# Five small reorderings in a two-block transformer kernel on one core: low parts ahead of residual sums, exponentials turned a step later, a product moved from GpSimd to VectorE, and output stores moved behind the last loads

**Profiler page.** How to read it: one execution, slowest core, us unless ns; L and a number is a source line. 1 busy time by engine, 2 the same in 40 slices (tenths; PEclk the granted TensorE clock), 3 DMA queues, 4 the chain that set the end, 5 groups by cost and what they waited for, 6 DMA issues and landing times.

```text
span 2223.6 us, 26735 instructions
## 1 busy us (share of the span) xinstructions
PE 2198.4 (99%) x10264; PEld 1819.5 (82%) x10264; DVE 1486.5 (67%) x1907; ACT 1040.2 (47%) x1358; POOL 99.8 (4%) x80
## 2 busy tenths in 40 slices
PE   7999999999999999999999999999999999999999
PEld 5878778878887778888888888888888888888887
DVE  7989778778876989656675555655555555454554
ACT  5545355443444455545464555445444444344442
POOL 0000000000000000000021100001000000000000
PEclk9999999999999999999999999999999999999999
DMA  9998578888886769645456554566666666666664
GB/s 358 380 339 318 167 264 293 314 280 292 293 306 233 291 240 359 227 126 178 161 172 218 151 190 143 178 190 181 189 190 189 189 190 188 191 187 190 190 189 142
DMA packets 140146, 504.02 MB, mean 227 GB/s; under 512 B 15697, under 2 KB 16241, under 8 KB 139249
## 3 DMA queue, kind: packets, MB, share of 16 engines
q1 hardware_dynamic: 139664, 502.09, 68.0%
q10 hardware_dynamic: 354, 0.22, 0.0%
HBM read 500.13 MB, written 2.11 MB: 226 GB/s over the span
## 4 chain that ended last, share of the span: by engine, by line
PE 89%; DVE 5%; DMA 3%; ACT 2%; issue 1%; SPq 0%; POOL 0%; DVEq 0%; ACTq 0%
PE ps L1099 73%; PE ps L1125 7%; PE ps L1191 3%; PE ps L1139 2%; DMA raw<-in_ret_in 2%; DVE wlo L1700 1%; DVE raw L1707 1%; DVE arena L1934 1%; DVE x L1942 1%; DMA arena<-in_ret_in 1%; ACT whi L1374 0%; PE ps L1292 0%; PE ps L1270 0%; PE ps L1269 0%; PE ps L1218 0%
## 5 line engine op out<-in xcount | busy, mean ns | idle before, releaser
L1700 DVE TENSOR_TENSOR wlo<-raw,whi 128x1024 fp32r<-128x1024 f32 (+1 forms) x711 | 867.4, 1226 | 565.6 <-ACT whi L1374 562.8
L1374 ACT ACTIVATE whi<-raw 128x1024 fp32r<-128x1024 f32 (+1 forms) x711 | 740.0, 1045 | 807.0 <-PE ps L1099 632.3
L1099 PE MATMUL ps<-whi,ahi 128*128 128x512 f32 x2466 | 781.2, 396 | 4.1 <-ACT arena L1493 3.5
L1099 PE MATMUL ps<-wlo,ahi 128*128 128x512 f32 x2466 | 765.6, 390 | 2.6 <-DVE wlo L1700 2.4
L1099 PE MATMUL ps<-whi,alo 128*128 128x512 f32 x2466 | 765.3, 390 | 0.0
L1099 PEld LDWEIGHTS ps<-wlo,ahi 128*128 128x128 f32 x2466 | 462.7, 188 | 103.2 <-DVE wlo L1700 5.3
L1099 PEld LDWEIGHTS ps<-whi,alo 128*128 128x128 f32 x2466 | 463.1, 188 | 97.4
L1099 PEld LDWEIGHTS ps<-whi,ahi 128*128 128x128 f32 x2466 | 453.7, 188 | 96.1 <-issue 4.2
L1707 DVE SCALAR_TENSOR_TENSOR raw<-raw,arena 128x1024 f32<-128x1024 f32 x184 | 223.9, 1219 | 1.0 <-DMA raw<-in_ada_t 1.0
L1125 PE MATMUL ps<-whi,ahi 128*128 128x512 f32 x254 | 99.5, 392 | 0.0
L1125 PE MATMUL ps<-wlo,ahi 128*128 128x512 f32 x254 | 98.9, 389 | 0.0
(11 more groups left out here) (224 smaller groups left out, 1331.1 us busy)
## 6 DMA issues: line engine op xcount, KB each, us to landing
raw<-in_mlp SPq DMA_DIRECT2D x256, 512.0 KB, 4.0
raw<-in_ret_in SPq DMA_DIRECT2D x188, 512.0 KB, 5.0
raw<-in_ada_t SPq DMA_DIRECT2D x184, 512.0 KB, 5.1
raw<-in_in SPq DMA_DIRECT2D x80, 512.0 KB, 4.4
raw<-in_ret_out SPq DMA_DIRECT2D x64, 512.0 KB, 5.1
raw<-in_mla_in SPq DMA_DIRECT2D x48, 512.0 KB, 4.8
raw<-in_mla_out SPq DMA_DIRECT2D x32, 512.0 KB, 4.0
raw<-in_out SPq DMA_DIRECT2D x32, 512.0 KB, 3.6
```

Of the source, the lines that this page charges most:

```text
L1099: mm = e.matmul(acc_[:, :], (ahi, alo, ahi)[m][:, slot, kb, tb * P:(tb + 1) * P], parts[m][:, chunk(n)], start=first and m == 0, stop=False)
L1374: e.activation(high(i)[:, 0:ncol], raw_of(n)[:, 0:ncol], ACT.Copy).then_inc(*s_hi.up(i))
L1700: e.tensor_tensor(low(i)[:, 0:ncol], raw_of(n)[:, 0:ncol], high(i)[:, 0:ncol].bitcast(F32), ALU.subtract).then_inc(*s_lo.up(i))
```

**Timings so far.**

| what | value |
|---|---|
| time, median of 3 | 2223.76 us (2223.07 to 2224.45) |
| the profiled execution | 2225.3 us, its span 2223.6 us |
| PE busy | 2198.4 us, 99% |
| VectorE (DVE) busy | 1486.5 us, 67% |
| ScalarE (ACT) busy | 1040.2 us, 47% |
| GpSimd (POOL) busy | 99.8 us, 4% |
| DMA, mean over the span | 227 GB/s |
| granted TensorE clock | 0.9 or more of full speed in all 40 slices |

**Computes.**

```python
def first_block(x, c, ...):
    c_act = jax.nn.silu(c)
    for i in range(DEPTH):                      # 2
        shift, scale, gate = split(c_act @ ada_w[i] + ada_b[i], 3)
        h = rmsnorm(x, norm_g[i]) * (1.0 + scale) + shift
        y = retention_branch(h, ...) if i == 0 else mla_branch(h, ...)
        x = x + gate * y
    return rmsnorm(x, final_norm_g)

def second_block(x, ...):
    p = rms_norm(x, attn_norm) @ w_in
    ...                                          # gating, convolution, dilated attention
    x = x + concatenate([y_a, y_b, y_c]) @ w_out
    h = rms_norm(x, mlp_norm)
    return x + square(relu(h @ w_mlp_in)) @ w_mlp_out
```

**Patch.**

- In `residual`, for layer 0, the splits of coming weight blocks are put into the order ahead of the last two sums.
- In the last quarter of the retention layer, one empty step lies between a norm and its gate, and one fewer ahead of the turns (the number of steps up to the turns stays).
- In the second half of the attention layer, the exponentials of the second quad are turned (transposed) one step later, and its values too.
- The product of `x` with the final norm's row (`xf`) is done by VectorE behind each pair of turned rows, not by GpSimd.
- The stores of the second to last product come as side jobs of the last one, behind four empty steps; the last sum and its store are cut into two of 256 columns.

```diff
@@ residual
                     adds.append((tb, n))
+            if layer == 0:
+                pump(ahead(at["used"]))
             while adds:
                 add()
@@ retention
-            side += [lambda h=h, p=p: ret_norm(p, h), lambda h=h, p=p: do("ret_gate", p, h)]
+            side += [lambda h=h, p=p: ret_norm(p, h)] + [None] * (p == 3 and h == 1) + [lambda h=h, p=p: do("ret_gate", p, h)]
-        side += [None] * (0, 1, 0, 2)[p] + [lambda j=j, p=p: ret_turn(p, j) for j in range(4)]
+        side += [None] * (0, 1, 0, 1)[p] + [lambda j=j, p=p: ret_turn(p, j) for j in range(4)]
@@ attention
-        side += [a[0], None, a[1], None, a[2], b[0], t[0], t[1], b[1], None, b[2], None, None, t[2], t[3]]
+        side += [a[0], None, a[1], None, a[2], b[0], t[0], t[1]]
+        side += [b[1], None, b[2], None, None] if half == 0 else [None, b[1], None, b[2], None]
+        side += [t[2], t[3]]
...
-                side += [None] + raw_turns("h2", 0, g, "gg") + squares("h2", g)
+                side.append(None)
+                for j, turn in enumerate(raw_turns("h2", 0, g, "gg")):
+                    side.append(lambda turn=turn, tb=j // 2, c=2 * g + j % 2: (turn(), do("final_product", tb, c)))
+                side += squares("h2", g)
@@ add_x
-                    do("x_add", name, tb, 2 * g + n, n, got[n, tb], final)
+                    if final and g and tb and n:
+                        for h in range(2):
+                            do("half_add", name, tb, 2 * g + n, n, got[n, tb], h)
+                            do("half_store", name, tb, 2 * g + n, h)
+                        continue
+                    do("x_add", name, tb, 2 * g + n, n, got[n, tb])
                     give(got[n, tb], "vec", ("x_add", name, tb, 2 * g + n))
+                    if final and g:
+                        do("x_store", name, tb, 2 * g + n)
@@ last products
         gemm(("mlp2", 7, n), 1, ("u", 7), range(8, 16), 1024, add_x(("mlp2", 7, n), n, final=True), 1 + n)
+        if n == 0:
+            side += [None] * 4 + [lambda tb=tb, c=c: do("x_store", ("mlp2", 7, 0), tb, c) for tb in range(2) for c in range(2)]
@@ SyncE
+            def x_store(name, tb, c):
+                w.wait_ge(*s_vec.on(("x_add", name, tb, c)))
+                e.dma_start(out[0, tb * P:(tb + 1) * P, chunk(c)], x[:, tb, chunk(c)]).then_inc(*s_out.up((tb, c)))
+
+            def half_store(name, tb, c, h):
+                cs = slice(c * 512 + h * 256, c * 512 + h * 256 + 256)
+                w.wait_ge(*s_vec.on(("half_add", h)))
+                e.dma_start(out[0, tb * P:(tb + 1) * P, cs], x[:, tb, cs]).then_inc(*s_out.up((tb, c, h)))
@@ VectorE (the same product is taken out of GpSimd's `square`)
+            def final_product(tb, c):
+                i = 2 * tb + c % 2
+                w.wait_ge(*s_vec.on(("res_add", "mla_out", 1, c // 2, tb, c % 2)))
+                w.wait_ge(*s_in["final_g"].on("in"))
+                if c >= 2:
+                    w.wait_ge(*s_act.on(("square", "xf", tb, c - 2)))
+                e.tensor_tensor(xf[:, i * 512:i * 512 + 512], x[:, tb, chunk(c)], fg[:, chunk(c)], ALU.mult).then_inc(*s_vec.up(("xf", tb, c)))
+            def half_add(name, tb, c, n, bank, h):
+                cs = slice(c * 512 + h * 256, c * 512 + h * 256 + 256)
+                w.wait_ge(*s_mm.on((name, n, tb)))
+                w.wait_ge(*s_vec.on(("x_add", ("mlp2", name[1] - 1, name[2]), tb, c)))
+                e.tensor_tensor(x[:, tb, cs], ps[bank[0]][:, h * 256:h * 256 + 256], x[:, tb, cs], ALU.add).then_inc(*s_vec.up(("half_add", h)))
```

More of the change, by code:

```diff
@@ L1070, in small_loads @@
                 e.dma_start(bmask, K[:, K_B2:K_B2 + 3 * 384].rearrange("p (a b) -> p a b", a=3)).then_inc(*s_in["bmask"].up("in"))
[L1072 to L1075, removed]
+            def x_store(name, tb, c):
[5 more added lines that the diff above has]
+                e.dma_start(out[0, tb * P:(tb + 1) * P, cs], x[:, tb, cs]).then_inc(*s_out.up((tb, c, h)))
             walk(dict(opening=opening, load=load, gate_load=gate_load, later_in=later_in, x_again=x_again, c_again=c_again, first_decays=first_decays, decays=decays, final_g=final_g,
-                      small_loads=small_loads, x_add=x_add))
+                      small_loads=small_loads, x_store=x_store, half_store=half_store))
             w.wait_ge(s_out.handle, s_out.value)
@@ L1416, in square @@
                     o = xf[:, i * 512:i * 512 + 512]
-                    w.wait_ge(*s_pool.on(("xf", tb, c)))
+                    w.wait_ge(*s_vec.on(("xf", tb, c)))
                     e.activation(o, o, ACT.Square, accum_out=stat[:, 48 + 4 * tb + c:49 + 4 * tb + c]).then_inc(*s_act.up(("square", "xf", tb, c)))
@@ L2115, in conv_split, with x_add @@
                 e.tensor_tensor(alo[:, 1, 4 + f, :], yb[f % 2], ahi[:, 1, 4 + f, :].bitcast(F32), ALU.subtract).then_inc(*s_at.up(("y2b", 4 + f)))
-            def x_add(name, tb, c, n, bank, final):
+            def final_product(tb, c):
[5 more added lines that the diff above has]
+                e.tensor_tensor(xf[:, i * 512:i * 512 + 512], x[:, tb, chunk(c)], fg[:, chunk(c)], ALU.mult).then_inc(*s_vec.up(("xf", tb, c)))
+            def x_add(name, tb, c, n, bank):
                 w.wait_ge(*s_mm.on((name, n, tb)))
@@ L2123, in x_add @@
                 e.tensor_tensor(x[:, tb, chunk(c)], ps[bank[0]][:, :], x[:, tb, chunk(c)], ALU.add).then_inc(*s_vec.up(("x_add", name, tb, c)))
-            walk(dict(split=split, adt=adt, opening=opening, mods=mods, gate_sum=gate_sum, mod_first=mod_first, norm_diag=norm_diag, half_stat=half_stat, half_diag=half_diag, half_mod=half_mod, half_low=half_low, mod_at=mod_at, split_at=split_at, angles=angles,
+            def half_add(name, tb, c, n, bank, h):
[3 more added lines that the diff above has]
+                e.tensor_tensor(x[:, tb, cs], ps[bank[0]][:, h * 256:h * 256 + 256], x[:, tb, cs], ALU.add).then_inc(*s_vec.up(("half_add", h)))
+            walk(dict(half_add=half_add, split=split, adt=adt, opening=opening, mods=mods, gate_sum=gate_sum, mod_first=mod_first, norm_diag=norm_diag, half_stat=half_stat, half_diag=half_diag, half_mod=half_mod, half_low=half_low, mod_at=mod_at, split_at=split_at, angles=angles,
                       reduced=reduced, tables=tables, part=part_, rope=rope, ret_scores=ret_scores, ret_values=ret_values,
@@ L2129, in vector_program @@
                       gg=gg, rstd=rstd, norm_pair=norm_pair, final_x=final_x, head_norm=head_norm, head_scale=head_scale, gating=gating,
-                      mixture=mixture, cx_out=cx_out, conv_taps=conv_taps, conv_split=conv_split, x_add=x_add))
+                      mixture=mixture, cx_out=cx_out, conv_taps=conv_taps, conv_split=conv_split, final_product=final_product, x_add=x_add))
         def pool_program(e):
@@ L2175, in c_rstd @@
                 root(st1[:, 4:8], st1[:, 0:4], 512, "c_rstd")
[L2177 to L2185, removed]
             def norm_pair():
@@ L2214, in pool_program @@
             walk(dict(opening=opening, norm_diag=norm_diag, half_stat=half_stat, rstd=norm_diag, ret_values=ret_values, c_zero=c_zero, c_rstd=c_rstd,
-                      square=square, norm_pair=norm_pair, small_loads=small_loads, head_norm=head_norm, zp_zero=zp_zero, u_out=u_out))
+                      norm_pair=norm_pair, small_loads=small_loads, head_norm=head_norm, zp_zero=zp_zero, u_out=u_out))
         def walk(does):
```

**After the run.** About level: a run takes 0.15% less time than it did.

The changed kernel takes 2221.18 us (2219.26 to 2223.65), the kernel before, run beside it, 2224.74 us (2222.18 to 2227.20), medians of 22 runs each. The ratio is 0.9985, 95% interval 0.9979 to 0.9991: by the ratio 3.3 us faster, 2.0 to 4.7 (the two medians differ by 3.6), where 4.8 were forecast. The profiled execution took 2221.8 us, with a span of 2220.1 us against 2223.6.

The account below looks back on a forecast made before the run. TensorE was taken to bound the kernel, busy 2198.4 of 2223.6 us. Gains of 5.6 us, less 0.4 at the end, gave 5.2 net; less half a microsecond for returning waits, 2219.0 us, range 2217.4 to 2221.2.

Parts of the forecast that it names:

- the likeliest case, faster by over 0.2%: Whole kernel: faster than the kernel before by over 0.2%, chance 0.58; within 0.2% had 0.39, slower by over 0.2% 0.03.
- The last five weight loads behind four output stores: At the end: loads no longer behind four stores, so the late high part comes in time; 0.60 us idle, about 1.2 us.
- The third turn of the exponentials waiting for a bank: Exponentials turned a step later: the third turn gets a bank the residual has freed; 0.76 us idle, about 1.2 us.
- The product of `x` with the norm's row on GpSimd: Without GpSimd's product beside VectorE's sums, TensorE's waits of 0.25 and 0.40 us go; about 1.1 us with restarts.
- The late low part in the last quarter of the retention layer: TensorE waits 1.55 us there behind two sums and a gate product on VectorE; about 1.8 us lost, all expected back.
- some 0.3 us more at the next residual: Residual after the retention layer's last quarter: the same move of the low part ahead of sums should bring some 0.3 us.
- the end: After the last sum: the fourth deferred store is issued after both half stores, so halving shortens nothing; 0.4 us counted lost.
- The half microsecond set aside for waits that come back on VectorE: Taken off the net gain for waits returning elsewhere on VectorE, saturated from 722 to 748 us; half a microsecond.

**Why the prediction was partly right.**

The change was forecast to win 4.8 us (2219.0 us) and won 3.3. The direction and four of the places were right; the likeliest case, faster by over 0.2%, was not met, as 3.3 us are 0.15%.

**What the kernel gained, and from what.** TensorE bounds it, and the main cause of the outcome is that five short stalls of it were removed, worth 4.5 us together, of which 0.3 us were lost on the way and 0.7 at the end. By TensorE's start times the stalls are:

- The last five weight loads behind four output stores: 1.3 us. The queue that issues both stood 16.5 us for the sum ahead of the first store. With the stores put back ahead of the loads the loads were issued at 2197.3 us, behind the stores, TensorE waited 0.61 us for a high part, and the gain of 1.3 us vanished; in the changed kernel they are issued from 2180.3 to 2191.2 us. The forecast had 1.2.
- The third turn of the exponentials waiting for a bank that the residual's last gate product on VectorE frees: 1.2 us. In the changed kernel that product is done 0.8 us before the turns begin (1072.96 against 1073.75 us). With the turn at its old step in the same run the wait of 0.76 us and the whole loss were back. The forecast had 1.2, and this cause.
- The product of `x` with the norm's row on GpSimd: 1.1 us (0.4 and 0.7). With the product on GpSimd at its new place in the order both were nil: beside GpSimd's product VectorE's sum of 512 columns took 1.22 us, alone 0.68, and the two low parts behind the sums took 4.55 us, alone 2.35. The forecast had 1.1. The Trainium skill (SBUF — State Buffer, "SBUF: two separate sides") says that a VectorE instruction with two inputs in SBUF and a GpSimd instruction that reads SBUF exclude each other for a whole instruction. The rows agree: the sum and the low parts, with both inputs in SBUF, drag, and the gate product, with one input in PSUM, takes 0.69 us beside GpSimd's product as without it.
- The late low part in the last quarter of the retention layer: 0.9 us, of 1.8 forecast.

**The step that failed: "about 1.8 us are lost there and I expect all back".** This is the wait for a low part at 722 us, in the last quarter of the retention layer. Half came, 0.9 us. The 1.8 us were read from the first late low part alone, and the next one was not followed. On VectorE's list the second low part comes after two sums, the first low part, the gate product and a product with streamed weights. Neither moving the first low part ahead of the sums nor moving the gate product one step changes that total, so the second is ready at the same moment, and TensorE waits there for 0.64 us instead. With only the early low part undone the gain was the same 0.91 us; with both parts undone it was nil and the wait of 1.54 us was back. In the changed kernel the moved gate step alters nothing: without it every engine has the same instructions in the same order. With the gate product moved behind the second low part the gain was 1.84 us.

**A second step that failed: some 0.3 us more at the next residual.** From 732 to 778 us the changed kernel lost 0.3 us: it won 0.2 up to 765 us and lost 0.5 behind it, where the residual's sums stand. The first explanation was that ScalarE's next high parts queue behind squares of the delayed sums. The order is indeed another: one high part starts 4.1 us behind the residual's first gate product and the next only at 8.5 us, where all start from 6.3 us in the kernel before. But the traces tie the loss to something else. In all eight the last high part ahead of this residual starts when its weights have landed, and the first gate product follows 2.24 us behind it, so the landing sets when everything there begins. The kernel before and the changed one:

```profile
759.02 1.06 ACT L1374 ACTIVATE whi<-raw 128x1024 fp32r<-128x1024 f32 x1 [0.23 <-DMA raw<-in_ret_out]
```

```profile
758.92 1.07 ACT L1394 ACTIVATE whi<-raw 128x1024 fp32r<-128x1024 f32 x1 [0.21 <-DMA raw<-in_ret_out]
```

The start of that high part plus TensorE's lead at 765 us tells how late it is for TensorE:

| kernel | its start plus the lead, us | won from 765 to 778 us |
|---|---|---|
| old order: product on GpSimd | 758.9 | 0.2 |
| old order: early low part undone | 758.9 | 0.2 |
| old order: the kernel before | 759.0 | 0 |
| old order: low part and gate undone | 759.7 | -0.7 |
| new order: stores and turn put back | 758.8 | 0.4 |
| new order: gate product later | 759.2 | 0.4 |
| new order: stores a step earlier | 759.7 | -0.1 |
| new order: changed | 760.1 | -0.5 |

In either order more is lost the later it is, and at the same lateness the new order stands 0.2 to 0.6 us better. So the early low part seems to be worth about what was forecast, and the reckoning left out the landing of the weights, which came 1.0 us later for TensorE in the changed kernel's trace than in that of the kernel before. These are single runs, and none moved the weights, so this is read off and not shown by an experiment. ScalarE waits 9.7 to 11.6 us for landing weights between 735 and 775 us in every trace, the kernel before too (the view of waits):

```profile
ACT whi L1374 <- DMA raw<-in_ret_out: 10.4, 8, 4.7
```

Why the two kernels with the largest leads, 3.5 and 4.3 us, gave back 0.9 and 0.6 us at 746 to 749 us stays open. A lead here is an upper bound of what stays.

**A term that was too small: the end.** It was foreseen that a whole store would be issued behind both halves, at 0.4 us. It cost 0.9 us, less 0.2 that the halving brings, 0.7 net: with the four stores a step earlier the stretch from the last sum to the end took 3.21 us, in the changed kernel 4.14, in the kernel before 3.42. The forecast gave no working for its 0.4 us. The two parts of the 0.9 us are of one size: the whole store is issued 0.5 us behind the second half, and it takes 0.4 us longer to land (1.9 us for the halves, 2.3 for whole stores). The Trainium skill (DMA: Bandwidth & Descriptors, "Anatomy of one DMA — SWDGE (gpsimd) path") fits a DMA as 2.0 us plus its bytes at 436 GB/s; by that, an estimate for another kind of queue, a half store takes 2.3 us and a whole one 2.6. The measured ones are 0.3 to 0.4 us shorter, and agree that halving saves only a little.

The half microsecond set aside for waits that come back on VectorE was too little: 0.9 us less at 722, 0.6 less near 770 (0.3 lost where 0.3 were to be won) and 0.3 more at the end make 1.8 us, which is, but for rounding, what lies between the 5.2 us reckoned and the 3.5 us of the profiled executions.

**What to carry to other kernels.**

When a stall is to be removed by moving work ahead of other work on the same in-order engine, follow the list to the second and third result that the bounding engine needs: the gain ends at the first one whose readiness did not move. On an in-order DMA queue a store that waits for a result also holds every load behind it; put it behind the loads, and count the steps, so that it still goes out before the last result's own store. A gain in a kernel that one engine bounds to 99% is best read from that engine's start times, instruction by instruction, since single runs differ by more than the parts are worth. And where two engines finish within 0.01 us of each other, as ScalarE's copy and VectorE's product did ahead of the third turn, the view of waits can name the wrong one; the kernel's own list of steps tells which of them is waited for.

**What the runs showed that was not expected.**

The runs of one kernel spread over 4.4 us (22 of the changed one). The traces differ most in the first 230 us, which no edit touches: TensorE's lead at 230 us is between 0.06 and 2.66 us. One piece of it is the granted clock. Windows of the kernel before and of the one with the early low part undone (PE, PEld, DVE, ACT, POOL busy, then granted clock, DMA share and GB/s):

```profile
100.00:118.00 18.00, 18.00 (x81) 14.93 (x80) 17.09 (x23) 11.20 (x12) 0.00 (x0) 1.00 1.02 388
118.00:128.00 10.00, 6.91 (x24) 5.28 (x24) 6.43 (x10) 6.85 (x11) 0.00 (x0) 0.83 0.99 399
```

```profile
118.00:128.00 10.00, 7.59 (x33) 5.84 (x32) 7.33 (x11) 7.91 (x12) 0.00 (x0) 1.00 0.98 381
```

TensorE was busy for all of the 18 us before. Then it stood idle, for 3.1 us in the kernel before and 2.4 us in the other, while ScalarE waited for landing weights (3.9 and 3.6 us in the view of waits). In the kernel before the granted clock fell to the lower of its two levels, 1.2 GHz, for a third of those 10 us; in the other run it did not. TensorE's lead grew from 0.75 to 2.60 us there, by 0.7 us over the idle time and by 1.2 us while the kernel before ran at the lower clock. Five of the eight traces have the fall, and the three without it have the largest leads at 230 us (2.45 to 2.66, the others at most 1.70). The profiled executions of the kernel before and of the changed one both have it, so it is in neither's favour.
